# Recurrent mixer of a two-layer trunk: scaled operands beside the projection, turns and sample reads between levels, state update in two parts

**Trace summary.** How to read it: one execution, slowest core, us unless ns; L and a number is a source line. 1 busy time by engine, 2 the same in 40 slices (tenths; PEclk the granted TensorE clock), 3 DMA queues, 4 the chain that set the end, 5 groups by cost and what they waited for, 6 DMA issues and landing times. The chain is left out here.

```text
span 1551.6 us, 29339 instructions
## 1 busy us (share of the span) xinstructions
PE 1472.9 (95%) x11071; PEld 982.9 (63%) x11071; DVE 626.2 (40%) x1628; ACT 299.1 (19%) x624; POOL 116.3 (7%) x122
## 2 busy tenths in 40 slices
PE   5999889989999999999998999799999999999996
PEld 2767777556666666666665688666666666666664
DVE  2038573723334343433335233733433334343434
ACT  0013112311111111111113221321111111111112
POOL 0000143000000000000000000100000000000000
PEclk8999798999999999999999999899999999999998
DMA  9996524779999999999993871389999999999971
GB/s 390 362 366 272 178 55 182 285 299 404 409 420 420 410 417 412 412 415 410 418 401 144 329 296 44 120 338 400 419 415 418 419 411 413 417 414 417 413 294 29
DMA packets 81361, 523.24 MB, mean 337 GB/s; under 512 B 14213, under 2 KB 14341, under 8 KB 21019
## 3 DMA queue, kind: packets, MB, share of 16 engines
q1 hardware_dynamic: 68587, 495.84, 78.6%
q0 software_dynamic: 12720, 26.63, 5.1%
HBM read 537.18 MB, written 4.74 MB: 349 GB/s over the span
## 5 line engine op out<-in xcount | busy, mean ns | idle before, releaser
L693 PE MATMUL psum<-ring,arena 128*64 128x256 f32 (+2 forms) x5552 | 706.7, 412 | 4.3 <-ACT arena L1264 2.3
L693 PEld LDWEIGHTS psum<-ring,arena 128*64 128x64 f32 (+1 forms) x5552 | 369.8, 139 | 297.8 <-issue 160.9
L1264 ACT ACTIVATE arena<-psum 128x256 f32<-128x256 f32 (+4 forms) x464 | 210.4, 489 | 1024.2 <-PE psum L693 529.0
L693 PE MATMUL psum<-arena 128*128 128x264 f32 (+2 forms) x1840 | 285.5, 324 | 4.1 <-DVE arena L1720 2.1
L693 PEld LDWEIGHTS psum<-arena 128*128 128x128 f32 (+1 forms) x1840 | 225.1, 171 | 62.7 <-issue 28.4
L1887 DVE TENSOR_TENSOR arena<-arena,psum 128x264 f32<-128x264 f32 x528 | 226.6, 429 | 9.3 <-PE psum L693 2.0
L693 PE MATMUL psum<-hT,ring 128*128 128x264 f32 x928 | 215.8, 390 | 6.2 <-DVE hT L1587 2.7
L693 PEld LDWEIGHTS psum<-hT,ring 128*128 128x128 f32 x928 | 176.4, 192 | 48.3 <-issue 19.9
L1914 DVE COPY arena<-psum 128x512 f32<-128x512 f32 x64 | 44.3, 692 | 274.1 <-PE psum L693 274.1
L654 POOL DMA_INDIRECT arena<-h_rows,slot_idx x68 | 67.6, 995 | 972.7 <-DVE slot_idx L1876 916.6
L696 PE MATMUL psum<-K,arena 128*128 128x128 f32 (+4 forms) x961 | 125.6, 270 | 7.3 <-DMA arena<-h_rows,slot_idx 5.4
(11 more groups left out here) (210 smaller groups left out, 478.8 us busy)
## 6 DMA issues: line engine op xcount, KB each, us to landing
ring<-in_moe_w_gate SPq DMA_DIRECT2D x128, 1024.0 KB, 11.4
ring<-in_moe_w_up SPq DMA_DIRECT2D x128, 1024.0 KB, 12.6
ring<-in_moe_w_down SPq DMA_DIRECT2D x128, 1024.0 KB, 9.5
ring<-in_w_mod SPq DMA_DIRECT2D x48, 1024.0 KB, 9.0
ring<-in_ab_w_in SPq DMA_DIRECT2D x13, 1024.0 KB, 7.8
ring<-in_gm_w_in SPq DMA_DIRECT2D x8, 1024.0 KB, 8.6
ring<-in_ab_w_out SPq DMA_DIRECT2D x4, 1024.0 KB, 5.7
ring<-in_gm_w_out SPq DMA_DIRECT2D x4, 1024.0 KB, 6.9
```

What stands on the lines that cost most here:

```text
L693: return nc.tensor.matmul(out, lhsT, rhs, start=start, stop=stop)
L1264: return nc.scalar.activation(out, in_, func, **kw)
```

**Starting point.**

- time, median of 3: 1550.62 us (1550.04 to 1553.24)
- span of the profiled execution: 1551.6 us
- TensorE busy: 1472.9 us (95%)
- VectorE busy: 626.2 us (40%)
- ScalarE busy: 299.1 us (19%)
- GpSimd busy: 116.3 us (7%)
- last projection tile copied out of PSUM: ends 163.71 us
- first gram product: starts 169.68 us
- first level product: starts 184.60 us
- output product of the mixer: starts 252.26 us
- side loads behind rwkv_free: issued from 249.76 us

**Task.**

```python
def _wkv_step(S, inp):
    r, w, k, v, kk, a = inp
    s_kk = jnp.einsum('bhij,bhj->bhi', S, kk)
    S = S * w[:, :, None, :] - s_kk[..., None] * (kk * a)[:, :, None, :] + v[..., None] * k[:, :, None, :]
    out = jnp.einsum('bhij,bhj->bhi', S, r)
    return S, out

def rwkv7_mixer(pb, ...):
    ...
    S_final, out = lax.scan(_wkv_step, wkv_prev.astype(f32), (tm(r_h), tm(w_h), tm(k_h), tm(v_h), tm(kk), tm(a_h)))
    mean = jnp.mean(out, axis=-1, keepdims=True)
    var = jnp.mean(jnp.square(out - mean), axis=-1, keepdims=True)
    out = (out - mean) * lax.rsqrt(var + GN_EPS) * gn_g + gn_b
    out = out + jnp.sum(r_h * k_h * r_k, axis=-1, keepdims=True) * v_h
    y = out.reshape(Bn, L, D_B).astype(pb.dtype) * g
    return y, pb[:, -1], S_final
```

**Change tried.** A_ and R_ get buffers of their own (the space of tmp, and ring slot 5), and are made before the last projection tile has been copied out. The turns of v_ and bb move beside projection tile 24, with copies by ScalarE; those of kh follow the grams, those of A_ the first level product. The reads of two heads are one product each: the state's 128 rows against four columns (s_reads), of which the other head's part is zero; half stand in level 1, half in level 4. GpSimd does the products with w and k for both halves ahead of the samples' u, and those with b and u behind it. Gain and bias of the head normalization move from the chunk loop behind the variance's operand, and the turn of the final state no longer stands ahead of the mean's sums. The side load of slot 5 waits for rwkv_free like the other six.

```diff
+        A_ = flat(52, 56)[:, 0:1024].rearrange("p (q t) -> p q t", q=QT)
+        R_ = ring[:, 5, 1024:2048].rearrange("p (q t) -> p q t", q=QT)
...
+        s_reads = ring[:, 5, 0:4 * QT * NSA].rearrange("p (n a) -> p n a", a=4)
...
# sync
-                if slot == MSLOTS + 1:
+                if slot == MSLOTS:
                     sp.wait_ge(S["rwkv_free"], 1)
# gpsimd
             for half in range(2):
...
-                pool.wait_ge(S["svec_in"], 96 * (half + 1))
+                pool.wait_ge(S["svec_in"], (96, 160)[half])
                 step(nc.gpsimd.tensor_tensor(Sp, Sp, w_rows, ALU.mult))
-                step(nc.gpsimd.tensor_tensor(b_rows, b_rows, u_col, ALU.mult))
-                step(nc.gpsimd.tensor_tensor(Sp, Sp, b_rows, ALU.subtract))
                 step(nc.gpsimd.tensor_tensor(k_rows, k_rows, v_col, ALU.mult))
                 step(nc.gpsimd.tensor_tensor(Sp, Sp, k_rows, ALU.add))
                 if half == 0:
-                    spread(1)
+                    spread(1, 0, w_rows)
+                    spread(1, 2, k_rows)
+                else:
+                    spread(1, 1, w_rows)
+            pool.wait_ge(S["samp_sb"], 1)
+            pool.wait_ge(S["svec_in"], 192)
+            for half, rows in enumerate((b_rows, w_rows)):
+                Sp = S_s[:, of_half[half], :]
+                u_col = s_u[:, of_half[half]].unsqueeze(2).broadcast_to([P, 16, HD])
+                step(nc.gpsimd.tensor_tensor(rows, rows, u_col, ALU.mult))
+                step(nc.gpsimd.tensor_tensor(Sp, Sp, rows, ALU.subtract))
                 for q in range(2 * half, 2 * half + 2):
...
# tensor
+            def tokens_of(src, bank):
+                for t in range(2):
+                    for q in range(QT):
+                        last = tr(psum[:, bank + t, q * P:(q + 1) * P], src[:, q, t * P:(t + 1) * P])
+                return last
...
                     last.then_inc(S["svec_tr"], 1)
+                    pe.wait_ge(S["pad_ready"], 2)
+                    pe.wait_ge(S["lora_sb"], 3)
+                    tokens_of(v_, 2)
+                    tokens_of(bb, 4).then_inc(S["tok_tr"], 1)
...
+            def sample_reads(a, b):
+                for pair in range(a, b):
+                    mm(psum[0:64, 6, 4 * pair:4 * pair + 4], S_cols[:, pair, :], s_reads[:, pair, :])
+
             pe.wait_ge(S["proj_sb"], PROJT)
-            pe.wait_ge(S["lora_sb"], 3)
-            pe.wait_ge(S["pad_ready"], 2)
-            for t in range(2):
-                for v, src in enumerate((v_, bb, kh)):
...
             pe.wait_ge(S["ops_ready"], 1)
-            pe.wait_ge(S["tok_sb"], 2)
...
             for t in range(2):
+                if t:
+                    pe.wait_ge(S["tok_sb"], 1)
                 gram(t, 0, 2 * t, 0)
                 gram(t, 1, 2 * t, 256).then_inc(S["gram_mm"], 1)
-            for t in range(2):
-                for q in range(QT):
-                    last = tr(psum[:, 4 + t, q * P:(q + 1) * P], A_[:, q, t * P:(t + 1) * P])
-            last.then_inc(S["atok_tr"], 1)
-            sample_reads(0)
-            sample_reads(1)
+            tokens_of(kh, 4).then_inc(S["tok_tr"], 1)
+            pe.wait_ge(S["swkv_in"], 32)
+            pe.wait_ge(S["svec_sb"], 1)
...
                     level_z(t, k)
-                    if k <= 2 and t == 0:
+                    if k == 1 and t == 0:
+                        sample_reads(0, QT * NSA // 2)
+                        pe.wait_ge(S["tok_sb"], 2)
+                        tokens_of(A_, 4).then_inc(S["atok_tr"], 1)
+                    if (k, t) in ((1, 1), (2, 0)):
...
+                    elif k == 4 and t == 1:
+                        sample_reads(QT * NSA // 2, QT * NSA)
+                        mm(psum[:, 6, 128:128 + 2 * QT * NSA], blk, s_prod.rearrange("p a n -> p (a n)")).then_inc(S["samp_mm"], 1)
...
             pe.wait_ge(S["s_sb"], NCH)
-            pe.wait_ge(S["o_sb"], NCH)
             for q in range(QT):
-                last = tr(psum[0:64, 0, q * P:(q + 1) * P], S0T[:, q, :])
+                last = tr(psum[0:64, 5, q * P:(q + 1) * P], S0T[:, q, :])
             last.then_inc(S["wkv_tr"], 1)
-            pe.wait_ge(S["wkv_sb"], 1)
+            pe.wait_ge(S["o_sb"], NCH)
             for q in range(QT):
                 last = mm(psum[:, q, 0:T], blk, outT[:, q, :])
             last.then_inc(S["gn_mm"], 1)
-            mixer_a_part((0, 1))
+            mixer_a_part((0,))
+            pe.wait_ge(S["wkv_sb"], 1)
+            mixer_a_part((1,))
# scalar
+                    act.wait_ge(S["tok_tr"], 1)
+                    f(Vtok, psum[:, 2:4, :], ACT.Copy)
+                    f(Btok, psum[:, 4:6, :], ACT.Copy).then_inc(S["tok_sb"], 1)
...
+            act.wait_ge(S["tok_tr"], 2)
+            f(Ktok, psum[:, 4:6, :], ACT.Copy).then_inc(S["tok_sb"], 1)
# vector
+            for o in range(2):
+                ps = slice(64 * o, 64 * o + 64)
+                for a, src in enumerate((kk, px)):
+                    V.tensor_copy(of_pairs(s_reads[ps, :, 2 * o + a]), src[ps, :, sm])
...
-            dve.wait_ge(S["proj_sb"], PROJT)
-            V.tensor_tensor(y_a, conv_t, conv_in[:, 4:8, :], ALU.mult).then_inc(S["mixed"], 1)
-            dve.wait_ge(S["mixed"], 2)
-
             V.tensor_tensor(A_, px[:, :, pr], kk[:, :, pr], ALU.mult)
             V.tensor_tensor(R_, cs[:, :, pr], r_[:, :, pr], ALU.mult)
             for c in range(NCH):
                 last = V.tensor_copy(PC[:, c, :], cs[:, :, c * CH + CH - 1])
             last.then_inc(S["ops_ready"], 1)
+            dve.wait_ge(S["ops_ready"], 1)
+            dve.wait_ge(S["proj_sb"], PROJT)
+            V.tensor_tensor(y_a, conv_t, conv_in[:, 4:8, :], ALU.mult).then_inc(S["mixed"], 1)
...
-            for t in range(2):
-                last = V.tensor_copy(Vtok[:, t, :], psum[:, 3 * t, :])
-            last.then_inc(S["tok_sb"], 1)
...
-                if c == 2:
-                    for q in range(QT):
-                        last = V.scalar_tensor_tensor(bonus[:, q], bonus[:, q], gn_b[:, q:q + 1], g_t[:, q], ALU.add, ALU.mult)
-                    v(last)
-                    v(V.tensor_tensor(g_t, g_t, over(gn_g, T), ALU.mult))
                 chunk_out(c)
...
             V.scalar_tensor_tensor(tmp, outT, 1.0 / HD, outT, ALU.mult, ALU.mult).then_inc(S["gn_c"], 1)
+            for q in range(QT):
+                last = V.scalar_tensor_tensor(bonus[:, q], bonus[:, q], gn_b[:, q:q + 1], g_t[:, q], ALU.add, ALU.mult)
+            v(last)
+            v(V.tensor_tensor(g_t, g_t, over(gn_g, T), ALU.mult))
             v(V.tensor_tensor(outT, outT, g_t, ALU.mult))
```

More of the change, by code:

```diff
@@ L272, in build @@
         TA = flat(52, 56)[:, 0:1024].rearrange("p (c q n) -> p c q n", c=NCH, q=QT)
+        A_ = flat(52, 56)[:, 0:1024].rearrange("p (q t) -> p q t", q=QT)
+        R_ = ring[:, 5, 1024:2048].rearrange("p (q t) -> p q t", q=QT)
         chunk_mem = Arena(ring[:, 8:12, :].rearrange("p s n -> p (s n)"), 8192)
-        A_, R_ = chunk_mem.take(QT, NPR), chunk_mem.take(QT, NPR)
-        Vtok, Btok, Ktok, Atok = (chunk_mem.take(2, 512) for _ in range(4))
-        rv, nUv = chunk_mem.take(2, H, CH), chunk_mem.take(2, H, CH)
+        Btok, Ktok, Atok = (chunk_mem.take(2, 512) for _ in range(3))
+        rv = chunk_mem.take(2, H, CH)
         conv_mem = Arena(ring[:, 8:12, :].rearrange("p s n -> p (s n)"), 8192)
         conv_in, conv_t = conv_mem.take(12, T), conv_mem.take(QT, T)
+        chunk_mem.at = conv_mem.at
+        Vtok = chunk_mem.take(2, 512)
+        chunk_mem.at = 3 * UNIT
+        nUv = chunk_mem.take(2, H, CH)
+        s_reads = ring[:, 5, 0:4 * QT * NSA].rearrange("p (n a) -> p n a", a=4)
         sh_out = ring[0:NSEQ, 10, 256:256 + PB]
@@ L598, in step, with spread @@
                 pool.wait_ge(S["pool_step"], n[0])
[L600 to L605, removed]
+            def spread(half, v, buf):
+                for o in range(2):
+                    pool.dma_start(buf[64 * o:64 * o + 64], vec_scratch[v, o, 16 * half:16 * half + 16].partition_broadcast(64)).then_inc(S["svec_in"], 16)
             pool.wait_ge(S["svec_out"], 16)
-            spread(0)
+            spread(0, 0, w_rows)
+            spread(0, 2, k_rows)
+            spread(0, 1, b_rows)
             with nc.allow_non_contiguous_dma(reason="small vectors"):
@@ L613, in _ @@
             pool.wait_ge(S["swkv_in"], 32)
-            pool.wait_ge(S["samp_u"], 1)
+            of_half = [slice(16 * half, 16 * half + 16) for half in range(2)]
             for half in range(2):
-                Sp = S_s[:, 16 * half:16 * half + 16, :]
-                v_col = s_v[:, 16 * half:16 * half + 16].unsqueeze(2).broadcast_to([P, 16, HD])
-                u_col = s_u[:, 16 * half:16 * half + 16].unsqueeze(2).broadcast_to([P, 16, HD])
-                pool.wait_ge(S["svec_in"], 96 * (half + 1))
+                Sp = S_s[:, of_half[half], :]
+                v_col = s_v[:, of_half[half]].unsqueeze(2).broadcast_to([P, 16, HD])
```

(65 more changed lines are left out.)

**Forecast.** The mixer was taken as a serial chain of TensorE and VectorE on which the expert weights wait. Gains of 4 us, 11 less 4, and 5, GpSimd nil, sum to 16, less 1 for imperfect hiding: 1536 us, range 1528 to 1546.

**Effect.** Faster: a run takes 0.95% less time than it did.

The changed kernel takes 1537.49 us (median of 4 runs, 1537.02 to 1539.65) against 1551.93 us before (median of 4 runs, 1550.04 to 1555.60). The ratio is 0.9905 with a 95% interval of 0.9889 to 0.9921: faster by 0.8 to 1.1%.

A forecast was written before the change was run, and what follows sets the result against it.

The forecast's parts named there:

- The head: Ahead of the grams: 16 turns beside the projection, which ends 1.9 us later; first gram product starts 4 us earlier.
- The reads: Between grams and levels: level loop starts 11 us sooner still; reads and turns moved between levels give back 4 us.
- Chunk loop and normalization: Behind the levels: 2.8 us from gain and bias, 1.5 from the state's turn, 1 from the clock; 5 us sooner.
- GpSimd: its stalls of VectorE: GpSimd's state products stall VectorE: some now fall on the level loop's turns, late ones vanish; nil within 4 us.
- The way to end slower: Six early GpSimd products stall levels 13 us, late side loads hold modulation products 10 us; about 1557 us; slower 0.05.

**Why the prediction was right in its total, and what was wrong in its sum.**

The main cause of the measured outcome is that work of the mixer's serial chain was taken off it at three places: turns and operands ahead of the grams (4.2 us by the two traces), gain and bias out of the chunk loop (4.0 us for that stage), and the state's turn, the slow clock and one of GpSimd's stalls out of the normalization (3.9 us). From the grams to the end of the levels, where the sample reads were moved, only 2.9 us came. Together that is 15.0 us in the mixer, and 14.4 us between the medians; 1536 us was forecast and 1537.5 measured.

- **The head: 4 us sooner by turns beside the projection. Right.** The projection's last copy came 1.75 us later (1.9 was charged) and the grams 4.2 us sooner. With the turns, copies and operands put back, the grams started 3.7 us later again.
- **The reads: 11 us won ahead of the levels, 4 us given back. This term was mis-sized.** The way from the first gram to the first level product did get 11.4 us shorter (14.9 to 3.5 us), but the levels got 8.5 us longer (31.6 to 40.1), so 2.9 us stayed instead of 7. Level 1 alone got 8.1 us longer: a stop of TensorE of 2.81 us, 3.57 us for the reads of one half and 1.97 us for eight turns now stand in it. The forecast priced a read at 0.05 us, from 109 old reads that took 5.93 us at half clock; a new read took 0.11 us at half clock in level 1 (32 in 3.57 us) and 0.06 us in level 4 (32 in 2.03 us). And it took all the time ahead of the levels for the reads'. In both kernels TensorE stops for about 3 us some 160 records behind the start of the grams and then runs at half clock: before, that lay inside the reads and looked like their cost; after, it lies inside level 1. With all reads put back ahead of the levels in their new form the mixer was only 1.2 us slower, and that trace has a stop of 2.65 us in level 2, where the changed kernel's has one of 0.35, so it is not shown that their place gains anything. With two transfers held back until level 1 (GpSimd's copies of w, k and b, and the last 1 MB of the output weights), the stop left level 1, which then ended 7.2 us sooner, and came back in level 2.
- **Chunk loop and normalization: 5 us. Right in kind, too small.** 7.9 us came (4.0 and 3.9). Gain and bias put back in the loop cost 3.85 us there and 1.25 us behind it, where TensorE's granted clock was 0.71 instead of 1.00 after the wait: the forecast took 2.8 us for the wait and 1 us for the clock. The state's turn put back ahead of the mean's sums cost 1.4 us, as counted (1.5). Together these two come to 6.5 us; the other 1.4 us stand beside 2.0 us less of stalls that GpSimd's products cause on VectorE in these two stages.
- **GpSimd: its stalls of VectorE nil within 4 us. At the edge of that.** In the kernel before, four VectorE operations lost 6.1 us beside GpSimd's products, in the changed kernel two lost 2.1 us. Level 5 got 1.8 us shorter where one of them went, which hides part of what the reads, the turns and the stop added to the levels. With GpSimd's old order and all else changed, level 5 took 7.1 us again instead of 5.7, the four bias products took 9.16 us instead of 1.70, and the normalization 6.4 us more. The forecast looked at stalls one by one where they stood, not at what the moved products would meet.
- **The way to end slower: six early GpSimd products stall the levels, side loads come late. It did not happen.** Turns in the levels kept their pace beside GpSimd's products, and the last side load was issued by 229.67 us, 28 us ahead of its use.

The two errors, 4 us too much for the reads and 3 us too little for what follows the levels, cancel; that the total came within 2 us is luck in this. The parts undone one by one (turns 5.2, reads 1.2, gain and bias 5.1, GpSimd's order 5.3, state's turn 1.4 us, each by its trace at the end of the stages it touches) sum to 18.2 us, more than the 15.0 of the whole. They lean on each other, as the bias products do on GpSimd's split, and the first two hold a stop of TensorE that the changed kernel's trace does not have.

**What to carry to other kernels.**

When a stage that looks serial is moved between others, ask first what in its time is its own: here a stop for no shown reason, and the low granted clock behind it, stayed at their place in TensorE's instruction stream while the reads that had stood there moved away. Price an operation on VectorE by what GpSimd does at its new place, and a removed wait of TensorE by the clock that it also restores (2.97 us of VectorE put back into the chunk loop cost 5.1 us here).

**What the runs showed of the hardware that was not expected.**

TensorE's stops lie at fixed counts of its records and depend on what the DMA engines do then. In the changed kernel the stop of 2.81 us comes 163 matmul records behind the start of the grams (128, 8 and 27); with the reads ahead of the levels it comes after 163 again (128, 8 and 27). With the two transfers held, 163 is passed without a stop, and a stop of 4.51 us comes 256 records later, after 419, while the DMA engines are busy without a break. In the changed kernel 419 is passed without one. Counted from the start of the program, the first stop comes behind 979 weight loads (one for each matmul record) in the kernel before and in all others but that with the transfers held; the later stops that wait for no semaphore and last 1.9 us or more lie 256, 383 and 511 records behind that, close to multiples of 128. The profile's instruction queue moves 16 KB packets (40 of them, 0.66 MB, before). In the eight traces there are eleven such stops, and in each a packet of that queue ends 1.3 to 1.7 us before TensorE goes on: at 169.00 us in the changed kernel, which goes on at 170.56, and at 181.26 with the transfers held, which goes on at 182.78. So instructions that arrive late behind the transfers fit every stop; what is not shown is that these packets hold TensorE's instructions, since no row names that. The Trainium skill, "Runtime: NRT & Kernel Launch", section "Instruction fetch mechanics", has the instructions refilled in blocks of 16 KiB and the cost of crossing such a boundary mostly hidden; if these stops are that, the 2.81 and 4.51 us are not hidden.

VectorE is not held up by GpSimd in every operation. In the changed kernel a pair of turns in level 2 ran beside a GpSimd product at its usual 1.30 us:

```profile
188.94 2.37 POOL L625 TENSOR_TENSOR ring<-ring 128x1024 f32<-128x1024 f32 x1 [5.22 <-DMA ring<-vec_scratch]
...
189.27 1.30 DVE L1741 STREAM_TRANSPOSE arena<-arena 128x512 f32<-128x512 f32 x2
```

A copy from SBUF to SBUF took 2.16 us beside one, and 0.42 us with the transfers held, where GpSimd did no product then; differences that read PSUM beside SBUF took their 0.7 us either way. The Trainium skill, "SBUF — State Buffer", section "Who interferes with whom", says that a VectorE instruction with two SBUF inputs blocks against a GpSimd instruction that reads SBUF, that copies in a fast mode do too, and that one with at most one SBUF input outside those modes does not; the trace agrees, with 9.16 instead of 1.70 us for products of two SBUF inputs and 1.30 us for the turns.
